# A fourth x buffer, earlier weight blocks, waits by byte overlap, and gate blocks three ahead in a hybrid decoder layer

## The edit

A fourth buffer xt3 is laid over the bytes of ub0, pt0 and pt1, which are used after the own tiles, and the junk output of the squares goes to the zone of ub1. The own tiles take four buffers in turn, the halo tiles three. The first two weight blocks wait for tile 0 and tile 1 where they waited for 1 and 2, the next two for tile 3 and 4 where they waited for 4 and 5. The copies of the gain go from ScalarE to VectorE. The attention tensors inherit waits only from tensors whose bytes they overlap. Gate block 2 is projected before the merges, and block db + 3 after merge db.

```diff
@@ place(), build_program()
+        span = {}
...
+            span[name] = (at, at + nbytes)
...
-        junk_at = zA.at
+        xt_t.append(place("xt3", [128, D], F32, at=zA.at))
         zM = Zone(tab_at, NTAB * 2)
         pm = zM.put("pm", [128, 8, 256], BF16)
+        junk = place("jk", [128, D], BF16, at=zM.at)
         uext1 = [zA.put("ub0", [128, UW], F32), zM.put("ub1", [128, UW], F32)]
-        junk = place("jk", [128, D], BF16, at=junk_at)
...
-        act(halfb[:, 0:1], stat[:, 0:1], AF.Square, 1, [B_stat0], [B_halfb])
+        act(halfb[:, 0:1], ones[:, 0:1], AF.Square, 1, [B_ones], [B_halfb])
@@ issue_x(j)
-            i = xt.take("x")
-            loaded[j] = i
+            i = loaded[j] = j % 4 if j < 9 else (j - 8) % 3
...
-                     writes=[B_x8], dsem="dx3", kb=896)
+                     writes=[B_x8], dsem="dx4", kb=896)
...
-        for j in range(3):
+        for j in range(4):
             issue_x(j)
-        w01 = [load_wblock(CU, [x_op[1]]), load_wblock(CU + 128, [x_op[2]])]
+        w01 = [load_wblock(CU, [x_op[0]]), load_wblock(CU + 128, [x_op[1]])]
@@ x_scale(j, bx)
-            xt.free(xi)
-            if j + 3 < 24:
-                if bx:
-                    inherit(xt.B[xi], bx)
-                issue_x(j + 3)
+            if bx:
+                inherit(xt.B[xi], bx)
+            nx = j + 4 if j < 7 else j + 3
+            if j != 7 and nx < 24:
+                issue_x(nx)
...
-            acopy(gb[:, 512 * q:512 * q + 512], pp_t[i][:], 512, [pp.B[i]], [B_gb])
+            vcopy(gb[:, 512 * q:512 * q + 512], pp_t[i][:], 1024, [pp.B[i]], [B_gb])
...
             if j == 1 or j == 2:
-                w01.append(load_wblock(CZP + (j - 1) * 128, [x_op[j + 3]]))
+                w01.append(load_wblock(CZP + (j - 1) * 128, [x_op[j + 2]]))
...
-        inherit(B_ub[0], [B_jk])
+        inherit(B_ub[1], [B_jk])
+        for b in [B_ub[0]] + ptr.B:
+            inherit(b, [xt.B[3]])
...
-        p1 = xt.B + xn.B + [B_gb] + B_ua + B_ub + ptr.B
-        for b in B_kS + B_qS + B_vS + rot.B + B_rot2 + E.B + B_ND:
-            inherit(b, p1)
+        old = [...]    # (name, Buf) of xt, x8, xn, gb, ua, ub0, pt
+        new = [...]    # (name, Buf) of kS, qS, vS, rot, rot2, E, ND
+        for nn, nb in new:
+            for on, ob_ in old:
+                if span[nn][0] < span[on][1] and span[on][0] < span[nn][1]:
+                    inherit(nb, [ob_])
...
         proj_z(6)
         gates(1)
         proj_z(7)
+        gates(2)
         TK.drain()
...
             merge(db)
-            if db + 2 < KC:
-                gates(db + 2)
+            if db + 3 < KC:
+                gates(db + 3)
```

More of the change, by code:

```diff
@@ L431, in build_program @@
         semnames = (["pe", "act", "dve", "pool", "sp"] + [f"dw{i}" for i in range(NW)]
-                    + [f"dx{i}" for i in range(4)] + [f"dc{i}" for i in range(8)] + [f"dp{i}" for i in range(3)]
+                    + [f"dx{i}" for i in range(5)] + [f"dc{i}" for i in range(8)] + [f"dp{i}" for i in range(3)]
                     + [f"drot{i}" for i in range(4)] + [f"dwo{i}" for i in range(4)]
@@ L802, in build_program @@
         B_ND = [Buf("ND0"), Buf("ND1")]
-        p1 = xt.B + xn.B + [B_gb] + B_ua + B_ub + ptr.B
-        for b in B_kS + B_qS + B_vS + rot.B + B_rot2 + E.B + B_ND:
-            inherit(b, p1)
+        nx = len(xt_t)
+        old = ([(f"xt{i}", xt.B[i]) for i in range(nx)] + [("xt2", B_x8), ("xt0", B_x8), ("xn0", xn.B[0]), ("xn1", xn.B[1]), ("gb", B_gb)]
+               + [("ua0", B_ua[0]), ("ua1", B_ua[1]), ("ub0", B_ub[0]), ("pt0", ptr.B[0]), ("pt1", ptr.B[1])])
+        new = ([(f"kS{i}", B_kS[i]) for i in range(2)] + [(f"qS{i}", B_qS[i]) for i in range(2)]
+               + [("vSb", B_vS[0]), ("vSc", B_vS[1])] + [(f"rot{i}", rot.B[i]) for i in range(2)]
+               + [(f"rot{i}", B_rot2[i]) for i in range(2)] + [(f"E{i}", E.B[i]) for i in range(3)]
+               + [(f"ND{i}", B_ND[i]) for i in range(2)])
+        for nn, nb in new:
+            for on, ob_ in old:
+                if span[nn][0] < span[on][1] and span[on][0] < span[nn][1]:
+                    inherit(nb, [ob_])
         def viewd(ap2, r):
```

## The computation

```python
def reference(x, norm_gain, w_in, b_gates, ..., w_branch_attn, w_branch_pool, w_out):
    h = rms_norm(x, norm_gain)                       # x: (2, 4096, 2048)
    proj = jnp.einsum('bsd,de->bse', h, w_in)        # 16384 columns
    q, k, v, z_attn, u_pool, z_pool, gates = jnp.split(proj, splits, axis=-1)
    ...                                              # 3 groups of dilated windows, 8 heads each
    y_attn = jnp.einsum('bsc,cd->bsd', attn * jax.nn.silu(z_attn), w_branch_attn)
    ...                                              # causal means over 2, 4, 8, 16 tokens, mapped
    y_pool = jnp.einsum('bsc,cd->bsd', pool * jax.nn.silu(z_pool), w_branch_pool)
    gate = jax.nn.sigmoid(gates + b_gates)
    g_attn, g_pool = jnp.split(gate, 2, axis=-1)
    merged = g_attn * y_attn + g_pool * y_pool
    return x + jnp.einsum('bsd,de->bse', merged, w_out)
```

## The kernel as it stood

| | us |
|---|---|
| time, median of 3 (lowest) | 1598.46 (1596.05) |
| the profiled execution's own time | 1598.04 |
| its span, slowest core (all cores from) | 1596.5 (1585.9) |
| TensorE (PE) busy | 1548.8 (97%) |
| VectorE (DVE) busy | 637.1 (40%) |
| ScalarE (ACT) busy | 604.2 (38%) |
| PE in the chain of waits that ended last | 91% |

### Its profile

One profiled execution on the slowest core, in us unless ns is written; L12 is line 12 of the kernel. 1 busy time (PEld: TensorE's weight loads), 2 busy tenths in 40 slices (PEclk: granted clock), 3 DMA queues, 4 the chain that ended last, 5 costly groups with the idle time before them and its releaser, 6 DMA issues.

```text
span 1596.5 us, 27008 instructions; the slowest of 8 cores (1585.9 to 1596.5 us)
## 1 busy us (share of the span) xinstructions
PE 1548.8 (97%) x10200; PEld 936.4 (59%) x10200; DVE 637.1 (40%) x835; ACT 604.2 (38%) x989; POOL 86.9 (5%) x168
## 2 busy tenths in 40 slices
PE   5799999999999999999999999999999999999998
PEld 4555667847784757748746874856544444444443
DVE  4578815046524535544155514455521111112221
ACT  4366625354434554446253434543631111111000
POOL 0000000000000000000000000000000111000000
PEclk9899999999999999999999999999999999999999
DMA  8698442113222133241124231143535555542883
GB/s 211 184 217 223 115 87 49 28 34 68 53 41 45 36 65 66 46 82 34 27 49 70 38 53 34 34 80 66 123 67 99 97 97 104 93 79 41 198 211 119
DMA packets 42929, 138.04 MB, mean 86 GB/s; under 512 B 7025, under 2 KB 8049, under 8 KB 39537
## 3 DMA queue, kind: packets, MB, share of 16 engines
q0 software_dynamic: 23552, 85.58, 32.2%
q1 hardware_dynamic: 14498, 42.29, 8.2%
q10 hardware_dynamic: 4752, 8.44, 1.8%
HBM read 206.86 MB, written 10.49 MB: 136 GB/s over the span
## 4 chain that ended last, share of the span: by engine, by line
PE 91%; DMA 4%; DVE 2%; ACT 2%; issue 1%; DVEq 0%; ACTq 0%; SPq 0%
PE p_pp L462 76%; PE p_pnd L462 6%; PE p_psc L462 5%; PE p_pS L462 4%; DMA s_xt<-xh 2%; DMA pt_spill<-s_pt 2%; DVE s_ub L473 1%; DVE s_xn L477 1%; ACT s_rr L466 1%; PE p_pnd L567 1%; ACT s_jk L544 0%; ACT s_xn L544 0%; DVE s_pt L477 0%; ACT s_hTh L470 0%; DVE s_rr L473 0%
## 5 line engine op out<-in xcount | busy, mean ns | idle before, releaser
L462 PE MATMUL p_pp<-s_hTo,s_wr 128*128 128x512 bf16 (+4 forms) x3616 | 766.8, 366 | 15.9 <-DMA s_wr<-w_in 6.6
L462 PEld LDWEIGHTS p_pp<-s_hTo,s_wr 128*128 128x128 bf16 x3616 | 344.3, 99 | 374.1 <-issue 22.8
L477 DVE SCALAR_TENSOR_TENSOR s_kS<-p_pp,s_cst,s_rr 128x512 bf16<-128x512 f32 (+1 forms) x96 | 94.7, 986 | 279.6 <-ACT s_rr L466 276.9
L462 PE MATMUL p_pp<-s_wr,s_hTo 128*128 128x256 bf16 x1536 | 176.6, 274 | 0.0
L462 PEld LDWEIGHTS p_pp<-s_wr,s_hTo 128*128 128x128 bf16 x1536 | 161.2, 119 | 7.2
L462 PE MATMUL p_pp<-s_wr,s_hTh 128*128 128x256 bf16 x1344 | 161.2, 275 | 3.5 <-ACT s_vSb L470 3.5
L462 PE MATMUL p_pp<-s_hTh,s_wr 128*128 128x512 bf16 (+1 forms) x768 | 155.1, 352 | 0.0
L466 ACT ACTIVATE s_rr<-p_pS 128x512 f32<-128x512 f32 x144 | 83.6, 580 | 181.8 <-PE p_pS L462 175.8
L462 PEld LDWEIGHTS p_pp<-s_wr,s_hTh 128*128 128x128 bf16 x1344 | 145.8, 137 | 6.5 <-issue 3.7
L466 ACT ACTIVATE s_rr<-s_rr 128x512 f32<-128x512 f32 x208 | 128.5, 618 | 19.0
L485 POOL DMA_DIRECT2D s_wr<-w_in x128 | 67.6, 529 | 1230.9 <-PE p_pp L462 767.3
(11 more groups left out here) (75 smaller groups left out, 1204.4 us busy)
## 6 DMA issues: line engine op xcount, KB each, us to landing
s_wr<-w_in POOLq DMA_DIRECT2D x128, 512.0 KB, 6.0
s_xt<-xh SPq DMA_DIRECT2D x23, 1024.0 KB, 10.9
s_wr<-w_y POOLq DMA_DIRECT2D x16, 512.0 KB, 6.1
s_wo<-w_out POOLq DMA_DIRECT2D x16, 512.0 KB, 8.3
s_xr<-xh ACTq DMA_DIRECT2D x32, 256.0 KB, 6.6
out<-s_ob SPq DMA_DIRECT2D x32, 256.0 KB, 5.0
pt_spill<-s_pt SPq DMA_DIRECT2D x8, 256.0 KB, 6.8
s_pT<-pt_spill SPq DMA_DIRECT2D x1, 2048.0 KB, 12.0
```

The source lines that it names most:

```text
L462: S.op("pe", lambda t: t.matmul(out, lhsT=lhsT, rhs=rhs, start=start, stop=stop), reads=reads, writes=writes, cost=n / 2400.0 + 0.0025)
L477: S.op("dve", lambda v: v.scalar_tensor_tensor(out=out, in0=in0, scalar=scalar, in1=in1, op0=op0, op1=op1), reads=reads, writes=writes, co ...
```

## A guess before measuring

TensorE was taken to bound the kernel, idle for 47.7 of 1596.5 us. Two waits with the clock behind one, 7.6 us, plus 7 us from the first 86 us made 14.6 us: 1584 us, range 1573 to 1595.

## On the chip

The edit saved 0.78% of the run time.

The changed kernel takes 1584.99 us (median), the kernel before 1598.37 us in the runs beside it: a ratio of 0.9922 with a 95% interval of 0.9909 to 0.9935, 13.4 us less by the medians. Runs in which one die ran at a disturbed clock are left out of every ratio here, and by the ratio the gain is 12.5 us.

The account below looks back on a forecast made before the run.

Parts of the forecast that it names:

- the two parts of its sum: Two TensorE waits with the lower clock behind one, 7.6 us, and idle time in the first 86 us, 7 us.
- The wait of the first v projection: TensorE's 3.48 us wait for a copy into vSb goes, with 1.7 us of lower clock in the 16 matmuls behind.
- The wait of the first merge for aT: Ahead of the first merge TensorE waits 2.36 us for aT; gate block 2 now fills that place.
- The first stage: From 16.28 to 85.70 us, an estimated 7 us gained of TensorE's 19.2 us of idle time.
- The middle stretch shrinks little, but the last own tiles arrive earlier: From 16.28 to 50.40 us a fourth buffer moves no fewer bytes; silu work starts earlier; within the 7 us.
- ScalarE's squares, which wait for tiles, hold back the u copies less: In the first 86 us, ScalarE's copies of u are delayed less by its squares; no size of its own.
- The way in which it could have ended slower: Earlier weight blocks delay tiles 1 to 3, two links 2.5 us longer each, some 1605 us; over 2% slower 0.03.

## Afterwards

### Why the prediction was right

The predicted time, 1584 us, was within 1 us of the measured 1584.99. That it came so near is in part luck, for the two parts of its sum were off in opposite directions.

The main cause of the gain lies in the two waits of TensorE that the change takes away behind the first stage. With three x buffers, the weight blocks one tile later and the gain copies on ScalarE put back, and the waits by overlap and the third gate block kept, the kernel took 1586.83 us against 1597.62 us of the kernel before, a ratio of 0.9935 where the full change has 0.9922: 10.8 of some 13 us. The larger piece is the waits by overlap: with these alone undone the ratio was 0.9954 (0.9937 to 0.9971), which is 0.0032 x 1598.4 = 5.1 us. With the third gate block alone undone the ratio was 0.9927 (0.9902 to 0.9953); its worth is shown by the traces and not by the time.

- **The wait of the first v projection for a copy that stood behind the store of pt (a pooled block, written out to memory), and the clock behind it: predicted 3.5 + 1.7 = 5.2 us.** The mechanism was right. The stretch from the first v to the first k matmul fell from 26.48 to 21.01 us (mean of the cores), 5.5 us; with the old waits it was 26.6 us again, and TensorE waited 5.95 us on the slowest core for a copy that stood behind the store. The clock was priced too low: the prediction counted the 16 matmuls behind the wait, and on the same core the 32 after them took 4.82 us where the same take 3.66. Over the eight cores of the kernel before the 5.5 us are 3.4 us of wait and 2.0 us of lower clock.
- **The wait of the first merge for aT (the attention output): predicted 2.36 us.** Right in the wait, too small in the whole: the stretch from the last attention matmul to the first output matmul fell by 3.4 us. On the core that the prediction read, the clock held after the wait; on four other cores of the same execution 16 matmuls behind it took 5.51 instead of 3.78 us. The two waits together gave 5.5 + 3.4 = 8.9 us by the traces where 7.6 were predicted.
- **The first stage: predicted 7 of 19.2 us of idle time.** This is the term that was too large. By the means of the eight cores the two stretches that it named, from 16.28 to 85.70 us, held 17.9 us of idle time and lost 3.0; another 1.8 us went before 16.28 us, where it counted nothing. The first turn of a halo tile on TensorE, which ends the stage, came 4.7 us earlier (mean of the cores), and the time rose by about 2 us when the three parts of the first stage were put back, which is not clear of the noise. The 19.2 us were read on the slowest core of one execution, whose first halo turn came at 85.54 us where the median of the cores was 82.03; part of what was read there was that core's own.
- **"The middle stretch shrinks little, but the last own tiles arrive earlier".** Both held, but the reason given for the first did not. From 16.28 to 50.40 us the slowest cores show TensorE's idle time 4.8 us lower (14.8 to 10.0), but the core read before was the one with the most, the others having 10.2 to 13.3 us; the means of the cores fell by 2.0 us, from 12.15 to 10.14. The prediction took a DMA share of 97% for a rate that could not rise, and it rose from 233 to 264 GB/s (means of the cores). The last own tile is squared, its first step on ScalarE once it has landed, at 51.0 us where it was 56.2.
- **"ScalarE's squares, which wait for tiles, hold back the u copies less".** This was right, and it is the wait that fell most: TensorE waited 6.7 us for the copies of the u blocks, and 0.4 us after the change (means of the cores, up to 86 us); with three buffers alone put back it was 3.2 us. Longer waits for weights and for the copies of turned tiles took part of it back, so that 4.8 us of idle time went in all.
- **The cause inside the first stage.** The prediction credited the fourth buffer and did not speak of the copies of the norm's gain. With three buffers and late weight blocks, but the gain copies on VectorE, the kernel took 1584.46 us, a ratio of 0.9925, close to the full change's 0.9922. With three buffers alone undone the ratio was 0.9921, with the weight blocks alone put back one tile later 0.9917. So the fourth buffer and the earlier weights, the parts that the change is named for, pay nothing that the timing shows. Moving the copies lets the first square start when tile 0 lands (8.86 us where it was 11.03) and cuts TensorE's wait for the first scaled tile from 5.9 to 3.8 us; whether it pays in time is not shown, 1584.46 against 1586.83 us in two kernels whose intervals overlap.
- **The way in which it could have ended slower, weight blocks that hold up tiles 1 to 3.** The delay happens, on tile 3: it is squared at 23.9 us with early weight blocks and at 20.3 us with late ones. It does not show in the time: with late ones TensorE waits 9.3 instead of 5.6 us for weights (means of the cores), and tile 4 comes at 33.6 instead of 29.5 us. The 1605 us given for this end do not follow from their terms: 1598.5 + 2 x 2.5 - 7.6 is 1596 us, and the other 9 us of lost clock were not worked out.

What stays open is the exact worth of the first stage. The traces say 3.0 to 4.7 us at the first halo turn, the timing about 2; the slowest core sets the time, and which core that is changes from execution to execution. Open too is why 10.8 us stayed with the old first stage where the two waits give 8.9 by the traces: its first halo turn came at 80.55 us, 1.8 us ahead of the kernel before (means of the cores of one execution each), which may be scatter.

### What to carry to other kernels

A rule that makes every new tensor wait for every old one is cheap to write and may put an unrelated store ahead of the busiest engine; waits by overlap of bytes took away 5 us here. Ask for each idle gap of TensorE whether other ready matmuls can be placed there, and count the lower clock behind a gap as well as the gap. Before idle time of a load stage is priced, or its gain is told, from the slowest core, look at the same stage on the other cores. Before a deeper ring is built, look at what the first engine in the loop does ahead of its first tile: here copies of the gain held up the first square by 2.2 us.

### What the hardware showed

- The same gap of 2.36 us ahead of the first merge let TensorE's clock fall on some cores and not on others. In one execution of the kernel before, the 16 matmuls behind it took 3.78 us on four cores and about 5.5 us on the other four. On core 2, one of these, the granted clock was at its lower level of 1.2 GHz (0.50) from 1169.50 to 1170.30 us and back at 2.4 GHz (1.00) from 1172.20 us; on core 3 it was 1.00 from 1176.48 to 1182.00 us, right behind the same gap. At the first v projection gaps of 2.3 to 4.7 us let it fall on all eight cores, for 1.6 to 3.0 us of lost time each. The Trainium skill, "TensorE: Matmul & The Clock Gate", section "HAM oscillation — how this bites in real kernels", says that a long enough wait between bursts of matmuls throttles TensorE again and the next burst starts cold. The trace shows this on four cores of eight for a gap shorter than those the section describes, and not on the other four; the measurement decides.
- A DMA share near 1 did not mean that the rate was at its end: by the means of the cores 0.99 went with 233 GB/s and 1.01 with 264 GB/s in the same stretch of the two kernels. Part of this is the mix. On the slowest cores the queue of the x tiles moved 7.20 MB there where it had moved 5.65, that of the weight blocks 1.85 where it had moved 2.05; in the changed kernel the first took 67.1% of the engines' time and the second 33.1%, so a megabyte of weights held the engines about twice as long as a megabyte of x. The weights are read as float and land as bf16, and the megabytes are those that land (512 KB a block), so two megabytes are read for each (memory read 206.86 MB in all where 138.04 MB were moved); x is float on both sides.
